# Adding products of zeros on TensorE beside the gated levels, beside attention and at phase ends and beginnings, and moving one query product of the second tile by two half rounds

## The chip, the cores and the metric

One core of one Trainium2 chip runs the kernel. The metric is the device time of one execution in microseconds (us). The engines are named PE (TensorE, the matrix engine; PEld is its weight load), DVE (VectorE), ACT (ScalarE), POOL (GpSimd) and SP (SyncE, which here only starts transfers). TensorE's clock is either 1.2 or 2.4 GHz; the profile gives the granted clock as a share of 2.4 GHz, so 0.5 is the lower level and 1.0 the higher.

## The reference, cut to what matters

256 tokens of width 1024 pass two layers. Layer 0 adds a gated linear attention and then a product-key expert stage, layer 1 adds an attention with forget gates and then an expert stage, and a norm ends it.

```python
# gated linear attention, per chunk of tokens and head
diff = bcum[:, :, :, None, :] - bcum[:, :, None, :, :]
attn = jnp.einsum('bhik,bhjk,bhijk->bhij', qc, kc, jnp.exp(diff))      # causal
# expert stage: 8 heads x 16 experts per token, out of 16384
ids, gates = best 16 of (top 16 keys x top 16 keys) per head, softmax
u = jnp.take(u_tab, idc, axis=0)
a = jax.nn.gelu(jnp.einsum('cd,chkd->chk', xc, u), approximate=False)
vv = jnp.take(v_tab, idc, axis=0)
out = jnp.einsum('chk,chkd->cd', gc * a, vv)
```

Every token needs 128 rows of `u_tab` and 128 rows of `v_tab`, 4 KB each, in each layer.

## The kernel before, in words

The tokens form two tiles of 128. Each tile passes each layer's expert stage, which makes four **phases** (line `PHASES`): layer 0 tile 0 (phase 0), layer 0 tile 1 (phase 1), layer 1 tile 0 (phase 2), layer 1 tile 1 (phase 3). A phase gathers 128 slots; a slot is one row of `u_tab` and one row of `v_tab` for each of the 128 tokens, 512 KB each. Two rings of 8 places hold the rows. A round is 8 slots, a phase 16 rounds or 32 **half rounds** ("halves" here), numbered 0 to 31 in each phase. An even half has slots 0 to 3 of the ring, an odd half slots 4 to 7.

For each half, POOL issues four gathers of `u` (L539) and four of `v` (L553), each as soon as its place in the ring is free. DVE multiplies the four `u` rows with the tokens (L838), ACT makes gelu, weights and one diagonal matrix per slot (L1219, L1224, L1232), and PE adds diagonal times `v` into the accumulator `acc` in PSUM (L1648) and frees the place with a semaphore. Slots 2 and 3 (`VEC_SLOTS`) are added by DVE instead (L848). So PE has two slots in an even half and four in an odd half. A slot is four instructions in the profile, so a PE group of 8 in line L1648 is an even half and one of 16 an odd half.

All the rest of the model is written by hand between these halves, in one order per engine. On PE that order stands at the end of the tensor block: a call `experts(ph, first, last)` runs halves, and other products stand between the calls. In phase 0, between the halves, stand the gated linear attention of tile 1 (its query product "q1", the products `kdec` and `state`, then eight levels `level(1, i)`, one after each of the halves 9 to 16, then `gla_heads(1)`), the output product `wo`, and the routing of the coming phases (`queries` and `scores`; DVE then picks keys and pairs and writes the row numbers that POOL gathers by). In the phases 1 and 2 the keys, values and queries of the forget-gate attention come first, then eight steps of that attention between the halves 12 to 19 (`ATT_AT`), then its output product, a norm and the routing.

Weights come by SP in one list, each block when the block that last had its place has been multiplied. The blocks of "q1" have the places 2 and 3 of `wbuf`, in which the query weights of the next routing step follow.

At the end of a phase `experts_end` closes `acc`, DVE adds it to the residual stream (L874) and `experts_begin` opens it anew; in phases 1 and 2 a norm of the result follows on ACT and DVE, and PE transposes it (`transpose_rows(("kv", b), ...)`) after half 1.

At the very start PE runs `WARM = 12` products of a zero matrix (L1665) until the first norm is ready; then come a transposition (L1471), the low-rank product and the query product (L1488). The zero matrix is 128 by 512 in bf16. Adding its product to an open accumulator changes nothing.

Names and lines that the steps below touch: `WARM` L16; the order of the PSUM pairs in `pair_uses` L165; `level_apply` of DVE L630; ACT's `take_q(1)` L1333; on PE `clear` L1475, `half` L1640 and `experts` L1652, `queries_gla` L1687 and its call for tile 1 L1764, the levels after it, `experts(0, 22, 24)` L1798, `experts(0, 28, HALVES)` L1809, and the loop over the phases 1 and 2 from L1812 with its attention loop L1862.

Of the kernel before, what the change touches and what calls it, by code (L numbers as in the profile page):

```python
# [15 lines left out]
WARM = 12  # L16
# [16 lines left out]
VEC_SLOTS = [2, 3]  # L33
PE_SLOTS = [j for j in range(RING) if j not in VEC_SLOTS]
# [130 lines left out]
def pair_uses():  # L165
# [20 lines left out]
    turn(("route", 0, 0, 1), ("k", 1), ("route", 0, 0, 2), ("q", 1), among=(0, 1))  # L186
    turn("kdec", "state", *[("level", 1, i) for i in range(LEVELS)], among=(0, 1))
# [38 lines left out]
def yoco_kernel(nc, a, out):  # L226
# [9 lines left out]
    with ExitStack() as ctx:  # L236
# [172 lines left out]
        def multiplied(key):  # L409

            return w_used, RELEASE_OF[key] + 1
# [167 lines left out]
        def _(dve):  # L579
# [50 lines left out]
            def level_apply(b, i):  # L630

                m = P >> (i + 1)
                e = scratch[:, (i % 2) * HALF:(i % 2 + 1) * HALF].rearrange("p (n c) -> p n c", c=2 * m)
                x = scratch[:, D + (i % 2) * HALF:D + (i % 2 + 1) * HALF].rearrange("p (n c) -> p n c", c=2 * m)
                kk = qkT[:, b, 1, :, :].rearrange("p h (n c) -> p (h n) c", c=2 * m)
                qq = qkT[:, b, 0, :, :].rearrange("p h (n c) -> p (h n) c", c=2 * m)
                dve.wait_ge(fade_ready, fades(b, i))
                if i >= 2:
                    dve.wait_ge(*full(("level", b, i - 2)))
                nc.vector.tensor_tensor(x[:, :, 0:m], kk[:, :, 0:m], e[:, :, 0:m], ALU.mult)  # L640
                nc.vector.tensor_tensor(x[:, :, m:2 * m], qq[:, :, m:2 * m], e[:, :, m:2 * m], ALU.mult
                                        ).then_inc(faded_ready, 1)
# [10 lines left out]
            def fades(b, i):  # L653

                return b * (LEVELS - 1) + i + 1
# [457 lines left out]
        def _(act):  # L1113
# [217 lines left out]
            experts(0, 5, 6)  # L1331
            act.wait_ge(*multiplied(("q1", 1)))
            take_q(1)  # L1333
            experts(0, 6, 7)
# [8 lines left out]
            for i in range(LEVELS - 1):  # L1343
                experts(0, 8 + i, 9 + i)
                fade(1, i)
# [98 lines left out]
        def _(pe):  # L1444
# [195 lines left out]
            def half(ph, r, q):  # L1640

                for k, j in enumerate(PE_SLOTS):
# [7 lines left out]
                    ins.then_inc(v_free, 1)  # L1650

            def experts(ph, first, last):  # L1652
                in_halves(pe, half, ph, first, last)
# [10 lines left out]
            for i in range(WARM):  # L1664
                nc.tensor.matmul(acc[:, i % 2, :], zeros16[:, 0:P], zeros16[:, :], start=True, stop=True)  # L1665
# [21 lines left out]
            def queries_gla(b, weights):  # L1687
                pair = take(("q", b))
                dst = flat(pair)
                clear(pair[:, 0, :])  # L1690
                for i in range(2):
                    last_product_T(weights, i, x_of(("mix0", b)), lambda m, mm: dst[0:mm, m * P:(m + 1) * P], HALF)
# [3 lines left out]
            queries_gla(0, "q")  # L1696
# [67 lines left out]
            queries_gla(1, "q1")  # L1764
# [16 lines left out]
            experts(0, 7, 9)  # L1781
            for i in range(LEVELS):
                experts(0, 9 + i, 10 + i)
                level(1, i)
            experts(0, 17, 18)
            gla_heads(1)
            experts(0, 18, 19)
# [10 lines left out]
            experts(0, 22, 24)  # L1798
# [10 lines left out]
            experts(0, 28, HALVES)  # L1809
            experts_end(0)  # L1810

            for ph, b in ((1, 0), (2, 1)):  # L1812
                before = PHASES[ph]
                experts_begin(ph)
                experts(ph, 0, 2)
# [46 lines left out]
                for at in range(12, 20):  # L1862
                    attention(b, ATT_AT[b][at])
                    experts(ph, at, at + 1)
# [8 lines left out]
                experts(ph, 22, 23)  # L1873
                experts(ph, 23, 24)
# [10 lines left out]
                experts(ph, 28, HALVES)  # L1885
# [38 lines left out]
```

## Time and profile before

| | |
|---|---|
| median of 3 runs | 1652.01 us (1648.18 to 1653.13) |
| the profiled execution, its own time | 1647.44 us |
| its span, first to last instruction | 1645.7 us |
| mean granted clock of TensorE | 0.882 |
| PE busy | 1257.7 us (76%) |
| DVE busy | 1113.6 us (68%) |
| POOL busy | 1009.2 us (61%) |
| ACT busy | 514.8 us (31%) |
| moved by DMA | 623.57 MB, mean 379 GB/s |

Busy time is that of the engine's instructions, from their start to their end as the profile models it; a matrix product that waits behind another in the pipeline is not told apart from one that runs. The views used below are the page (shares, 40 slices of the span, the chain of work that ended last), the table of stretches (busy time of each engine, granted clock and DMA in a stretch chosen by hand), and the timeline of one engine. A line of the timeline has start, duration, engine, source line, operation, output and inputs, shapes, the number of instructions merged into it, and in brackets the idle time before it with what released it.

### The profile page before, as it was taken

Reading aid. Unit: us, or ns where it says so; the run is one execution under the profiler, and the core shown is the slowest. Engines: PE = TensorE matmul, PEld = TensorE weight load, DVE = VectorE, ACT = ScalarE, POOL = GpSimd, SP = SyncE. Lnnn points to the kernel's source line nnn. Section 1 sums busy time; section 2 is a strip of 40 time slices with the busy share of each in tenths; the row PEclk is TensorE's granted clock in tenths of the full one; section 3 lists DMA queues with packets and bytes.
Section 4 is the critical chain, followed back from the end, with each engine's and each line's share of the span. In section 5 each row is a group of like instructions: output and inputs, shape, how many; then the busy total and the mean of one; then the engine's idle time right before and its main releaser. Section 6 shows DMA issues by size and latency. Waiting matters only on the chain.

```text
span 1645.7 us, 15625 instructions
## 1 busy us (share of the span) xinstructions
PE 1257.7 (76%) x4534; PEld 703.5 (43%) x4560; DVE 1113.6 (68%) x2405; ACT 514.8 (31%) x1398; POOL 1009.2 (61%) x1061
## 2 busy tenths in 40 slices
PE   8988877677855897786896598988888676766664
PEld 6555533343532555543362274744445244322221
DVE  3338777757678756756469758764658879855556
ACT  4222235422223312344213431245322222322222
POOL 3007757765667563675666755566567766777774
PEclk9999998888987898988998799998899888788877
DMA  9349999999999899999999999999899999999997
GB/s 375 83 145 345 416 418 419 418 413 340 415 418 420 308 363 377 417 419 361 390 415 419 418 358 418 419 419 362 300 418 417 419 381 372 388 418 418 419 420 294
DMA packets 186333, 623.57 MB, mean 379 GB/s; under 512 B 25600, under 2 KB 25600, under 8 KB 186256
## 3 DMA queue, kind: packets, MB, share of 16 engines
q0 software_dynamic: 147456, 536.94, 82.1%
q1 hardware_dynamic: 38800, 85.71, 13.7%
q8 instruction: 35, 0.57, 0.1%
q14 instruction: 42, 0.34, 0.1%
HBM read 621.53 MB, written 1.05 MB: 378 GB/s over the span
## 4 chain that ended last, share of the span: by engine, by line
PE 42%; DVE 22%; DMA 18%; issue 7%; ACT 5%; POOL 5%; DVEq 0%; SPq 0%; ACTq 0%
PE acc L1648 22%; DMA u_ring<-in_peer_u,ids 13%; DVE u_ring L838 11%; PE pair L1501 6%; DVE h L848 6%; PE pair L1573 5%; PE pair L1488 5%; POOL v_ring L553 4%; DMA wbuf<-in_peer_w_q 2%; ACT L1219 2%; DMA wbuf<-in_fox_w_o 1%; ACT weights_s L1224 1%; POOL u_ring L539 1%; ACT diag L1232 1%; DVE scratch L702 1%
## 5 line engine op out<-in xcount | busy, mean ns | idle before, releaser
L1648 PE MATMUL acc<-v_ring,diag 128*128 128x512 f32 x1524 | 781.4, 670 | 312.9 <-ACT diag L1232 309.5
L838 DVE SCALAR_TENSOR_TENSOR u_ring<-u_ring,pair 128x1024 f32<-128x1024 f32 x508 | 601.2, 1217 | 219.6 <-DMA u_ring<-in_peer_u,ids 214.9
L553 POOL DMA_INDIRECT v_ring<-in_peer_v,ids x512 | 495.9, 969 | 346.8 <-PE acc L1648 237.6
L539 POOL DMA_INDIRECT u_ring<-in_peer_u,ids x512 | 500.3, 977 | 270.2 <-issue 233.9
L1648 PEld LDWEIGHTS acc<-v_ring,diag 128*128 128x128 f32 x1524 | 320.6, 217 | 721.1 <-issue 582.2
L1219 ACT ACTIVATE gelus<-dots 128x4 f32<-128x4 f32 x128 | 26.5, 207 | 585.5 <-DVE u_ring L838 585.1
L848 DVE SCALAR_TENSOR_TENSOR h<-v_ring,weights_s,h 128x1024 f32<-128x1024 f32 x128 | 164.2, 1283 | 18.0 <-ACT weights_s L1224 11.3
L1232 ACT ACTIVATE diag<-ident,weights_s 128x128 f32<-128x128 f32 x381 | 125.3, 391 | 7.0
L1219 ACT ACT_TABLE_LOAD x56 | 71.8, 1283 | 161.7 <-DVE u_ring L838 161.2
L1573 PE MATMUL pair<-xT,wbuf 128*128 128x128 f32 x896 | 107.9, 283 | 15.1 <-DMA wbuf<-in_peer_w_q 13.2
L1573 PEld LDWEIGHTS pair<-xT,wbuf 128*128 128x128 f32 x896 | 106.9, 199 | 18.7 <-DMA wbuf<-in_peer_w_q 14.7
L1224 ACT ACTIVATE weights_s<-gelus,gates 128x1 f32<-128x1 f32 x512 | 109.1, 283 | 8.7 <-ACT gelus L1219 3.3
L1501 PE MATMUL pair<-wbuf,xT 128*128 128x512 f32 x184 | 82.5, 596 | 7.8 <-DMA wbuf<-in_kv_w 4.5
L698 DVE MAX8 top<-pair 128x8 f32<-128x128 f32 x64 | 15.0, 286 | 61.6 <-PE pair L1590 61.6
L1501 PEld LDWEIGHTS pair<-wbuf,xT 128*128 128x128 f32 x184 | 34.3, 190 | 52.4 <-issue 39.7
L838 DVE DVE_READ_ACCUMULATOR u_ring<-u_ring,pair 128x1 f32 x508 | 41.7, 82 | 0.0
L802 DVE TENSOR_REDUCE neg_max<-pair 128x2 f32<-128x256 f32 (+1 forms) x16 | 8.9, 555 | 46.4 <-PE pair L1603 46.4
L647 DVE COPY_PREDICATED late<-masks,pair 128x512 f32<-128x512 uint8 x16 | 11.6, 724 | 37.5 <-PE pair L1530 37.5
L1488 PE MATMUL pair<-gain,wbuf 128*128 128x128 f32 x256 | 31.4, 285 | 5.4 <-DMA wbuf<-in_fox_w_q 5.4
L1174 ACT ACTIVATE queryT<-pair 128x512 f32<-128x512 f32 x16 | 9.5, 592 | 83.0 <-PE pair L1573 83.0
L1488 PEld LDWEIGHTS pair<-gain,wbuf 128*128 128x128 f32 x256 | 31.0, 201 | 8.3 <-DMA wbuf<-in_fox_w_q 7.0
L691 DVE TENSOR_TENSOR h<-h,pair 128x1024 f32<-128x1024 f32 x4 | 4.9, 1220 | 40.7 <-PE pair L1501 40.7
(199 smaller groups left out, 1058.9 us busy)
## 6 DMA issues: line engine op xcount, KB each, us to landing
wbuf<-in_peer_w_q SPq DMA_DIRECT2D x24, 1024.0 KB, 12.2
wbuf<-in_kv_w SPq DMA_DIRECT2D x10, 1024.0 KB, 9.8
u_ring<-in_peer_u,ids POOLq DMA_INDIRECT x512, 8.7
v_ring<-in_peer_v,ids POOLq DMA_INDIRECT x512, 8.5
wbuf<-in_fox_w_q SPq DMA_DIRECT2D x8, 1024.0 KB, 9.8
wbuf<-in_fox_w_o SPq DMA_DIRECT2D x8, 1024.0 KB, 10.3
wbuf<-in_gla_w_o SPq DMA_DIRECT2D x7, 1024.0 KB, 8.3
wbuf<-in_gla_w_in SPq DMA_DIRECT2D x6, 1024.0 KB, 10.3
```

Of the source, the lines that this page charges most:

```text
L539: pool.indirect_dma_start(u_ring[:, j, :], None, u_rows, bass.IndirectOffsetOnAxis(ap=ids[:, b, at:at + 1], axis=0)).then_inc(u_loaded[j], 16)
L553: pool.indirect_dma_start(v_ring[:, j, :], None, v_rows, bass.IndirectOffsetOnAxis(ap=ids[:, b, at:at + 1], axis=0)).then_inc(v_loaded[j], 16)
L702: ins = nc.vector.match_replace(work[:, g, :], vals[:, g, 0:8], src[:, g, :], LOW)
L838: nc.vector.scalar_tensor_tensor(out=u_ring[:, j, :], in0=u_ring[:, j, :], scalar=1.0, in1=near, op0=ALU.mult, op1=ALU.mult, accum_out=dot ...
L848: nc.vector.scalar_tensor_tensor(out=h[:, b, :], in0=v_ring[:, jv, :], scalar=weights_s[:, jv:jv + 1], in1=h[:, b, :], op0=ALU.mult, op1=A ...
L1219: nc.scalar.activation(gelus[:, s], dots[:, s], ACT.Gelu).then_inc(dots_free, 1)
L1224: ins = nc.scalar.activation(weights_s[:, j:j + 1], gelus[:, j:j + 1], ACT.Copy, scale=gates[:, b, bass.ds(r * RING + (j - ph * SLOTS), 1)])
L1232: nc.scalar.activation(diag[:, k, :], ident[:, :], ACT.Copy, scale=weights_s[:, j:j + 1]).then_inc(diag_ready, 1)
L1488: ins = nc.tensor.matmul(dst(m // P, mm), w[:, k, m:m + mm], x[:, c], start=(n < P and c == 0), stop=last)
L1501: ins = nc.tensor.matmul(dst[:, o, :], x[:, c, :], w[:, k, o * HALF:(o + 1) * HALF], start=(c == 0), stop=(c == KC - 1))
L1573: ins = nc.tensor.matmul(dst[:, 0, m * P:(m + 1) * P], w[:, k, m * P:(m + 1) * P], x[:, c, :], start=False, stop=(c == KC - 1 and m == 3))
L1648: ins = nc.tensor.matmul(acc[:, i, :], diag[:, k, :], v_ring[:, j, i * HALF:(i + 1) * HALF], start=False, stop=False)
```

## The change

`half` gets a count `more` for even and odd halves: after each slot's products PE runs that many products of zeros into `acc`. `FULL = (9, 4)` is 9 after each of the two slots of an even half and 4 after each of the four of an odd half, `SOME = (5, 2)` likewise 5 and 2. `FULL` is given to the halves 22, 23 and 28 to 31 of the phases 0, 1 and 2 and to the halves 0 and 1 of the phases 1 and 2. `SOME` is given to the halves 9 to 18 of phase 0 (beside the levels) and 12 to 19 of the phases 1 and 2 (beside attention). Ahead of `experts_begin` of the phases 1 and 2 stand 20 products of zeros into a free PSUM pair, and `WARM` is 20 instead of 12. Phase 3 gets none. The query product of tile 1 stood between half 4 and half 5 in one piece; now its first part stands after the `state` product ahead of half 7, and its second between half 7 and half 8. ACT takes the result ahead of `fade(1, 0)`, and DVE's first `level_apply` waits for that. The PSUM pairs rotate accordingly.

```diff
 D = 1024
-WARM = 12
+WARM = 20
 KC = D // P
...
 VEC_SLOTS = [2, 3]
+
+FULL, SOME = (9, 4), (5, 2)
 PE_SLOTS = [j for j in range(RING) if j not in VEC_SLOTS]
...
-    turn(("route", 0, 0, 1), ("k", 1), ("route", 0, 0, 2), ("q", 1), among=(0, 1))
-    turn("kdec", "state", *[("level", 1, i) for i in range(LEVELS)], among=(0, 1))
+    turn(("route", 0, 0, 1), ("k", 1), ("route", 0, 0, 2), among=(0, 1))
+    turn("kdec", "state", ("q", 1), *[("level", 1, i) for i in range(LEVELS)], among=(0, 1))
     turn(("o", 1), ("route", 0, 0, 3), ("T", "o0", 1), ("wo", 0, 1), ("T", "ffn0", 1), ("route", 0, 1, 0), ("route", 0, 1, 1),
...
                 dve.wait_ge(fade_ready, fades(b, i))
+                if i == 0:
+                    dve.wait_ge(*freed(("q", b)))
                 if i >= 2:
...
             take_query(0, 0, 2)
-            experts(0, 5, 6)
-            act.wait_ge(*multiplied(("q1", 1)))
-            take_q(1)
-            experts(0, 6, 7)
+            experts(0, 5, 7)
             gate_exp(0, 0, 2)
...
                 experts(0, 8 + i, 9 + i)
+                if i == 0:
+                    act.wait_ge(*multiplied(("q1", 1)))
+                    take_q(1)
                 fade(1, i)
...
-            def half(ph, r, q):
+            def warm(dst, n, start=False):
+
+                for i in range(n):
+                    nc.tensor.matmul(dst[:, i % 2, :], zeros16[:, 0:P], zeros16[:, :], start=start, stop=start)
+
+            def half(ph, r, q, more=(0, 0)):
...
                     ins.then_inc(v_free, 1)
-
-            def experts(ph, first, last):
-                in_halves(pe, half, ph, first, last)
+                    warm(acc, more[q])
+
+            def experts(ph, first, last, more=(0, 0)):
+                in_halves(pe, lambda ph, r, q: half(ph, r, q, more), ph, first, last)
...
             pe.wait_ge(zeros_ready, 1)
-            for i in range(WARM):
-                nc.tensor.matmul(acc[:, i % 2, :], zeros16[:, 0:P], zeros16[:, :], start=True, stop=True)
+            warm(acc, WARM, True)
             pe.wait_ge(consts, 3)
...
-            def queries_gla(b, weights):
-                pair = take(("q", b))
-                dst = flat(pair)
-                clear(pair[:, 0, :])
-                for i in range(2):
+            def queries_gla(b, weights, parts):
+                if 0 in parts:
+                    clear(take(("q", b))[:, 0, :])
+                dst = flat(pair_of(("q", b)))
+                for i in parts:
                     last_product_T(weights, i, x_of(("mix0", b)), lambda m, mm: dst[0:mm, m * P:(m + 1) * P], HALF)
...
             decays(0)
-            queries_gla(0, "q")
+            queries_gla(0, "q", range(2))
             pair = take(("k", 0))
...
             scores(0, 0, 2)
-            queries_gla(1, "q1")
             experts(0, 5, 6)
...
             fills("state", ins)
-            experts(0, 7, 9)
+            queries_gla(1, "q1", [0])
+            experts(0, 7, 8)
+            queries_gla(1, "q1", [1])
+            experts(0, 8, 9)
             for i in range(LEVELS):
-                experts(0, 9 + i, 10 + i)
+                experts(0, 9 + i, 10 + i, SOME)
                 level(1, i)
-            experts(0, 17, 18)
+            experts(0, 17, 18, SOME)
             gla_heads(1)
-            experts(0, 18, 19)
+            experts(0, 18, 19, SOME)
             queries(0, 0, 3)
...
             weight_out(0, 1, (2, 3))
-            experts(0, 22, 24)
+            experts(0, 22, 24, FULL)
             transpose_rows(("ffn0", 1), xn[:, 1, :])
...
             scores(0, 1, 1)
-            experts(0, 28, HALVES)
+            experts(0, 28, HALVES, FULL)
             experts_end(0)
...
                 before = PHASES[ph]
+                pe.wait_ge(*freed(("route", *before, 0)))
+                warm(pair_of(("route", *before, 0)), 20, True)
                 experts_begin(ph)
-                experts(ph, 0, 2)
+                experts(ph, 0, 2, FULL)
                 transpose_rows(("kv", b), rows)
...
                     attention(b, ATT_AT[b][at])
-                    experts(ph, at, at + 1)
+                    experts(ph, at, at + 1, SOME)
                 transpose_rows(("o1", b), rows)
...
                 spread_gain("ffn1", b)
-                experts(ph, 22, 23)
-                experts(ph, 23, 24)
+                experts(ph, 22, 23, FULL)
+                experts(ph, 23, 24, FULL)
                 transpose_rows(("ffn1", b), xn[:, b, :])
...
                 scores(1, b, 1)
-                experts(ph, 28, HALVES)
+                experts(ph, 28, HALVES, FULL)
                 experts_end(ph)
```

## Rows read from the trace of the kernel before

**Rows 1.** The page: slices of the span, and the chain that ended last by engine.
```profile
PEclk9999998888987898988998799998899888788877
...
GB/s 375 83 145 345 416 418 419 418 413 340 415 418 420 308 363 377 417 419 361 390 415 419 418 358 418 419 419 362 300 418 417 419 381 372 388 418 418 419 420 294
...
PE 42%; DVE 22%; DMA 18%; issue 7%; ACT 5%; POOL 5%; DVEq 0%; SPq 0%; ACTq 0%
```

**Rows 2.** Table of stretches: PE, PEld, DVE, ACT, POOL, granted clock, DMA share, GB/s.
```profile
144.00:365.00 221.00, 167.23 (x613) 96.53 (x616) 161.06 (x339) 79.59 (x205) 156.44 (x162) 0.88 1.02 415
...
365.00:395.00 30.00, 18.45 (x39) 7.85 (x38) 29.27 (x82) 7.78 (x20) 13.62 (x14) 0.77 0.86 312
...
540.00:600.00 60.00, 53.66 (x285) 36.98 (x286) 30.24 (x60) 20.26 (x63) 34.56 (x36) 0.94 0.87 304
...
750.00:800.00 50.00, 42.22 (x119) 20.92 (x118) 30.16 (x52) 16.91 (x54) 31.44 (x33) 0.90 0.94 348
...
940.00:965.00 25.00, 19.02 (x100) 12.87 (x100) 14.60 (x26) 14.78 (x45) 13.03 (x14) 0.86 0.87 317
...
1120.00:1195.00 75.00, 64.58 (x210) 33.52 (x209) 40.30 (x70) 27.45 (x76) 45.49 (x48) 0.89 0.89 322
...
1335.00:1350.00 15.00, 14.70 (x83) 10.45 (x82) 10.03 (x15) 2.93 (x10) 10.23 (x11) 1.00 0.91 313
...
198.00:214.00 16.00, 11.08 (x69) 9.77 (x70) 13.80 (x53) 2.53 (x10) 5.14 (x6) 0.89 1.04 416
...
508.50:514.30 5.80, 5.79 (x7) 2.52 (x8) 5.64 (x13) 0.83 (x3) 4.54 (x5) 0.50 1.03 420
```

**Rows 3.** Timeline of PE, 1312 to 1353 us: zeros, an even and an odd half.
```profile
1312.51 0.61 PE L1638 MATMUL acc<-zeros 128*128 128x512 bf16 x2 [1.39 <-DVE h L874]
...
1312.95 3.60 PE L1648 MATMUL acc<-v_ring,diag 128*128 128x512 f32 x8
...
1346.16 7.10 PE L1648 MATMUL acc<-v_ring,diag 128*128 128x512 f32 x16 [0.30 <-PE pair L1573]
```

**Rows 4.** Timeline of PE, the first 16 us.
```profile
1.37 4.91 PE L1665 MATMUL acc<-zeros 128*128 128x512 bf16 x12 [1.37 <-POOL zeros L497]
...
9.14 1.94 PE L1471 MATMUL pair<-ident,rows 128*128 128x128 f32 x8 [2.87 <-DVE rows L606]
...
12.19 3.59 PE L1488 MATMUL pair<-xT,narrow 128*16 128x128 f32 x16 [1.11 <-ACT xT L1142]
```

**Rows 5.** Timeline of PE and POOL, 208 to 215 us.
```profile
208.24 3.84 PE L1488 MATMUL pair<-xn,wbuf 128*128 128x128 f32 x32 [2.35 <-DMA wbuf<-in_gla_w_in]
...
214.07 0.94 POOL L553 DMA_INDIRECT v_ring<-in_peer_v,ids  x1 [9.41 <-PE acc L1648]
```

**Rows 6.** Timeline of PE, then DVE, 332 to 365 us.
```profile
332.53 9.24 PE L1648 MATMUL acc<-v_ring,diag 128*128 128x512 f32 x16 [5.42 <-ACT diag L1232]
...
364.36 0.89 DVE L698 MAX8 top<-pair 128x8 f32<-128x128 f32 x4 [14.01 <-PE pair L1590]
```

**Rows 7.** Timeline of PE at the ends of phases 0 and 1.
```profile
508.51 10.01 PE L1648 MATMUL acc<-v_ring,diag 128*128 128x512 f32 x16 [8.54 <-ACT diag L1232]
...
533.66 9.37 PE L1648 MATMUL acc<-v_ring,diag 128*128 128x512 f32 x16 [9.29 <-ACT diag L1232]
...
549.73 6.43 PE L1648 MATMUL acc<-v_ring,diag 128*128 128x512 f32 x8 [5.82 <-ACT diag L1232]
...
906.17 9.15 PE L1648 MATMUL acc<-v_ring,diag 128*128 128x512 f32 x16 [5.33 <-ACT diag L1232]
...
930.47 8.94 PE L1648 MATMUL acc<-v_ring,diag 128*128 128x512 f32 x16 [9.29 <-ACT diag L1232]
```

**Rows 8.** Timeline of PE beside attention of phase 1, then of phase 2.
```profile
773.97 8.69 PE L1648 MATMUL acc<-v_ring,diag 128*128 128x512 f32 x16 [7.04 <-ACT diag L1232]
...
1113.28 9.69 PE L1648 MATMUL acc<-v_ring,diag 128*128 128x512 f32 x16 [3.32 <-ACT diag L1232]
...
1168.16 9.54 PE L1648 MATMUL acc<-v_ring,diag 128*128 128x512 f32 x16
```

## The prediction

> **What bounds the kernel now.** I read the page's slices first [rows 1]. In most slices the transfers run at 418 to 420 GB/s and never above, so this is their ceiling; there the end is set by bytes, and a faster PE gives nothing. The chain of waits nevertheless gives PE 42% and DMA 18% [rows 1], because it names the last releaser even where the transfers behind it are at their ceiling. So I looked for the stretches where the transfers fall below the ceiling, for only there is time to be won or lost. The table of stretches shows six of them after the start [rows 2]: 365 to 395 us (312 GB/s), 540 to 600 (304), 750 to 800 (348), 940 to 965 (317), 1120 to 1195 (322), 1335 to 1350 (313). The length times the missing share of 419 gives 7.7 + 16.5 + 8.5 + 6.1 + 17.4 + 3.8, some 60 us. In them the rings are not refilled because PE, DVE and ACT are late. From 144 to 365 us, where the levels of tile 1 stand, the transfers run at 415 GB/s with a granted clock of 0.88 [rows 2]. The first slices, too, are below the ceiling (83, 145 GB/s); there PE works through the first tile's products.
>
> Last, the timeline of PE, for the clock. After PE idled 8.54 us, half 31 of phase 0 starts at 508.51 us and the granted clock is 0.50 up to 514.3 us [rows 2, 7]. An odd half takes 7.1 us and an even half 3.6 us at 2.4 GHz [rows 3]; this one took 10.01, so the low clock cost 2.9 us. The other odd halves after idle time cost 1.6 to 2.6 us more than 7.1 [rows 6 to 8]. This is what the change can win, once per half that stands on the path.
>
> **The price of a product of zeros.** Two of them start at 1312.51 us and the next product at 1312.95 [rows 3]: 0.22 us each at 2.4 GHz. Twelve took 4.91 us at the start [rows 4]: 0.41 us at 1.2 GHz. At the higher clock, then, `FULL` makes an odd half 7.1 + 16 x 0.22 = 10.6 us and an even one 3.6 + 18 x 0.22 = 7.6; `SOME` makes them 8.9 and 5.8. The zeros behind the last slot belong to this, since what follows in PE's order waits for them too. An odd half with `FULL` is thus longer than the 8.9 to 10.0 us that the low clock makes of it today, and one with `SOME` gains only where today's takes over 8.9. An even half mostly stands ahead of idle time (5 to 9 us before the odd half that follows [rows 7]), which hides its zeros; where PE runs without a pause they are paid.
>
> The Trainium skill (TensorE: Matmul & The Clock Gate, section Back-to-back issue gap) gives about 0.13 us per product of 512 columns in a sustained stream. By that the eleven odd halves below would be cheaper by 0.09 us per zero, an estimate of 1.4 us per half with `FULL` and 0.7 with `SOME`, and the sum would come out at some -4.5 us. The row of two zeros [rows 3] differs from it, and the measurement decides.
>
> **The change part by part.**
>
> Start. PE is the chain from 1.4 to 16 us and nearly throughout the first tile. The transposition took 1.94 us and the low-rank product 3.59 us, behind 2.87 us of idle time after the zeros [rows 4]. At the higher clock both would take half, 2.8 us less. Eight more zeros cost 8 x 0.22 to 8 x 0.41 = 1.8 to 3.3 us, of which 2.87 are idle today. Bounds: -2.8, +0.5. I take **-2.2**, nearer the gain, as the zeros leave hardly a pause there.
>
> q1. PE waits in it for its second block (2.35 us), half 5 runs behind it, and POOL waits 9.41 us for half 5's places [rows 5]. The move takes this away. But the transfers run at 416 GB/s from 198 to 214 us [rows 2]: the queue was long enough. Bounds: -9.4 (if the stall is paid later) and +1 (its halves now delay half 7 and half 8 instead). The two weight blocks behind q1 in SP's list, those of the fourth routing step of tile 0, come two half rounds later too, far ahead of their use after half 18. DVE's new wait is for an ACT copy that stands directly ahead of the `fade` that DVE waits for anyway; queued behind it are DVE's level products and next dots. I take **0**: cover is the ceiling of the transfers; without it, the 9.4.
>
> Levels. Ten halves with `SOME`; those up to half 16 lie under the ceiling: **0**. Half 17 and half 18 stand on the way to the routing for which DVE waits 14.01 us at 364.36 [rows 6], ahead of the first of the six stretches. Half 17 goes from 9.24 to 8.9 (-0.3) if the clock holds, half 18 is followed by work without pause (+2.2). A start of half 17 that is earlier, thanks to the halves before, takes something back: **+1.0**, bounds -1.5 and +3.5 (zeros at the low clock).
>
> End of phase 0. Half 31 goes from 10.01 to 10.6 (+0.6), and the sum of the residual waits for it. The 20 zeros (4.4 us) and half 0 with its zeros fit into the 9.29 us before half 1 [rows 7]. Half 1 goes from 9.37 to 10.6 (+1.2), and the transposition for the keys stands behind it. Then PE idles 5.82 us, which no zero fills, so the even half at 549.73 still takes some 6.4 [rows 7]. **+1.8**, bounds -2.8 (that half at 3.6) and +5 (both odd halves also start low).
>
> End of phase 1. 9.15 to 10.6 and 8.94 to 10.6 [rows 7]: +3.1; and half 31 starts late, since the zeros of the halves 29 and 30 (7.5 us) exceed the 5.33 us of idle time before it: +0.7. **+3.8**, bounds 0 and +6.5. End of phase 2: the same pattern without the second half, **+1.5**, bounds 0 and +3.
>
> Attention of phase 1. Halves 15, 17 and 19 stand on the path; the last took 8.69 us after 7.04 us idle [rows 8]. The zeros of the even half before shorten that to 4.8, and halves started low after 5.3 us [rows 7]. So 8.9 if the clock holds (+0.2), up to 10.7 if not: **+2.0** for the three, bounds 0 and +6.
>
> Attention of phase 2. Three halves like that at 1113.28 us (9.69 after 3.32 us idle [rows 8]); the even half's zeros leave 1.1 us of pause, so the clock holds: 3 x -0.8 = -2.4. Half 19 (9.54) comes after a pause that stays long: 8.9 plus some 1.8, +1.2. **-1.2**, bounds -4 and +1.
>
> The halves 22 and 23 and the halves 28 to 30 lie under the ceiling: 0.
>
> Sum: -2.2 + 0 + 1.0 + 1.8 + 3.8 + 1.5 + 2.0 - 1.2 = **+6.7 us**. The profiled execution's own time is 1647.4 us with a span of 1645.7; it would become 1654.1. It lies 4.6 us under the median of 1652.0, which would become 1658.7. Some of that 4.6 may be where the clock happened to fall, which the sum has counted in, so I take **1657 us**.
>
> **Rivals.**
>
> A, the clock holds (faster). Place: the pauses of 4 to 6 us that remain before the odd halves beside attention and after half 1. If the zeros before them keep 2.4 GHz through the pause, half 2 falls to 3.6 twice (-5.6), attention of phase 1 costs 0.6, that of phase 2 gives -3, the start -2.8, and the ends and the levels keep some +6: about -5, so 1647. It decides from the point where a pause of 5.8 us [rows 7] no longer brings the low clock. Against it: 5.33 us did [rows 7]. 0.20.
>
> B, the stall at 214 us is real (same). If the longer queue pays later, -9.4 + 6.7: 1649. Against it: 416 GB/s [rows 2]. 0.10.
>
> C, the zeros lie beside work everywhere but at the start and in attention of phase 2 (same): -3.4, so 1649. For it: the transfers are at the ceiling most of the time. 0.17.
>
> D, a zero costs less than its row because it overlaps its neighbours. At half the price, 0.11 us, five odd halves with `FULL` cost 1.8 us less each and six with `SOME` 0.9: -14 + 6.7, so 1645. Against it: the row of two zeros [rows 3]. 0.05. The Trainium skill's figure named above points this way; the row decides.
>
> E, the zeros themselves run at 1.2 GHz (the change does not do what it says): an odd half that starts low takes 1.6 to 2.9 us more than the forecast; over some six of them +11: 1668. For it: the pauses stay. 0.10.
>
> The forecast has 0.38, with a range of its own of 1651 to 1664.
>
> **How the numbers follow.** A measurement of this kernel can tell some 0.3% (5 us) from no change. Forecast: 0.30 slower, 0.08 same. E: slower. A: 0.16 faster, 0.04 same. B: 0.05 faster, 0.05 same. C: 0.02 faster, 0.13 same, 0.02 slower. D: 0.03 faster, 0.02 same. Together 0.26 faster, 0.32 same, 0.42 slower. The range of 1640 to 1668 takes in A to E and leaves out a stall paid in full together with A.
>
> **What would show it.** Right: odd halves with `FULL` near 10.6 us and with `SOME` near 8.9; the transposition at the start near 1.0 us and the low-rank product near 1.8; no 9.41 us wait of POOL near 214 us, and yet 415 GB/s or so from 144 to 365 us; the even half after half 1 still over 6 us; the stretches at the ends of phases 0 and 1 longer, that of phase 2's attention shorter. Wrong: a mean granted clock near 1.0 beside attention of phase 1, an even half 2 of 3.6 us, or a total under 1647 us.

## The result, and the profile after

The changed kernel takes 1680.33 us (median of 4 runs, 1677.1 to 1680.52) against 1650.38 us before (4 runs): a ratio of 1.0186, with a 95% interval of 1.0171 to 1.0201. That is 30 us slower, where 1657 us, some 5 us slower, was forecast, in a range of 1640 to 1668. The sign was right, the size was not.

The page of the changed kernel, in the lines that answer to [rows 1]:

```profile
PEclk9999988898989899998999999999999988787777
...
GB/s 372 95 127 369 415 418 419 360 395 316 416 418 417 292 357 407 418 419 311 379 416 402 393 339 418 419 419 353 291 418 417 380 373 375 386 405 398 420 420 299
```

The clock did rise: the mean granted clock is 0.908 against 0.882, and of the 14 slices that stood at 7 or 8 ahead of phase 3 (the first 31) eight stand at 9. Yet the transfers fell: the slices of 360, 395 and 316 GB/s stand where 418, 413 and 340 were. The stretches that answer to [rows 2] (the same gathers, by POOL's count, so later by what had been lost until then), with columns as there:

```profile
144.00:375.00 231.00, 188.44 (x706) 105.04 (x706) 161.11 (x339) 79.75 (x206) 159.22 (x162) 0.90 1.01 401
375.00:405.00 30.00, 18.25 (x38) 7.92 (x38) 29.27 (x83) 7.79 (x20) 13.81 (x14) 0.83 0.78 276
553.00:613.00 60.00, 53.86 (x291) 37.14 (x290) 27.89 (x53) 20.26 (x63) 33.04 (x35) 0.94 0.84 291
761.00:815.00 54.00, 46.55 (x140) 23.13 (x141) 30.21 (x52) 19.16 (x60) 31.56 (x34) 0.89 0.88 313
962.00:988.00 26.00, 20.16 (x105) 13.49 (x104) 14.26 (x24) 14.79 (x45) 12.26 (x14) 0.87 0.82 277
1143.00:1220.00 77.00, 70.90 (x254) 36.63 (x253) 40.39 (x70) 29.59 (x84) 45.53 (x49) 0.96 0.89 318
1366.00:1380.00 14.00, 13.70 (x80) 9.98 (x79) 9.57 (x15) 2.97 (x11) 10.24 (x11) 1.00 0.86 295
```

From 144 us to the routing, 401 GB/s over 231 us stand where 415 over 221 us stood. By length times the missing share of 419 that is 9.9 us lost against 2.1. The six short stretches lose 10.2 + 18.3 + 13.7 + 8.8 + 18.6 + 4.1, some 74 us against 60. Together that is some 22 of the 33 us between the two profiled spans.

**A ledger from POOL.** Every kernel here issues the same 1024 gathers in the same order, so the last gather of a half round is a mark that can be compared. In POOL's timeline of before the one that ends half 7 of phase 0 is:

```profile
219.22 0.94 POOL L553 DMA_INDIRECT v_ring<-in_peer_v,ids  x1 [0.78 <-PE acc L1648]
```

and in that of the changed kernel:

```profile
208.64 0.93 POOL L555 DMA_INDIRECT v_ring<-in_peer_v,ids  x1 [0.30 <-issue]
```

The difference of the two starts, -10.6 us, is one entry of this table. It holds the start in before, and for five kernels the difference from it in us (e1, e6, e7 and e10 are the experiments below).

| phase | half | before | changed | e1, move alone | e6, even zeros | e7, odd zeros | e10, pauses |
|---|---|---|---|---|---|---|---|
| 0 | 5 | 186.68 | +0.2 | +1.1 | +0.7 | -0.3 | -1.4 |
| 0 | 7 | 219.22 | -10.6 | -8.6 | -8.9 | -8.9 | -10.9 |
| 0 | 13 | 280.76 | +0.2 | -0.9 | -1.2 | -0.7 | -3.4 |
| 0 | 21 | 363.70 | +9.8 | -1.1 | +0.4 | +7.2 | -3.3 |
| 1 | 4 | 558.91 | +13.2 | -1.1 | -1.2 | +12.4 | -8.1 |
| 1 | 12 | 673.71 | +11.1 | -2.9 | -0.2 | +10.3 | -8.6 |
| 1 | 21 | 782.92 | +16.8 | -1.5 | +1.7 | +18.7 | -10.1 |
| 2 | 4 | 955.08 | +22.7 | -1.2 | -1.7 | +25.8 | -14.2 |
| 2 | 12 | 1062.75 | +22.9 | -1.3 | -1.8 | +26.3 | -15.9 |
| 2 | 21 | 1177.98 | +25.3 | -1.1 | -6.9 | +31.3 | -19.3 |
| 3 | 4 | 1347.05 | +30.1 | -1.3 | -8.6 | +35.5 | -20.9 |
| 3 | 31 | 1627.09 | +32.6 | -1.2 | -10.6 | +35.3 | -22.8 |

In the changed kernel's column nearly all of the 33 us between the two profiled spans arises beside the levels (from -10.6 to +9.8), at the three phase ends (+3.4, +5.9, +4.8) and beside attention (+5.7, +2.4). The lead of 10.6 us at half 7 is no part of the gain or the loss: e1, which only has the move, loses it as well. Each column is one execution, so an entry is good to some 3 us: beside the attention of phase 1, where e9 below has the same code as the changed kernel, its delay grows by 8.4 us and the changed kernel's by 5.7.

POOL's list of waits says who held it back: places of `v` that PE had not freed, in total us, number of waits and the longest, before:

```profile
POOL v_ring L553 <- PE acc L1648: 237.6, 179, 18.8
```

and in the changed kernel:

```profile
POOL v_ring L555 <- PE acc L1657: 268.8, 186, 16.6
```

The difference is 31.2 us, the size of the loss.

**Why zeros beside the levels are paid in full.** This is the chain of waits of one round there in before (start, duration, what), from the odd half 11 to the next:

```profile
271.40 9.09 PE acc L1648 x16
280.49 0.91 PE pair L1530 x8
...
281.42 0.74 DVE late L647
...
283.41 1.21 DVE h L848
...
285.92 3.52 DVE u_ring L838 x6
...
292.46 2.05 PE acc L1648 x2
```

The odd half, the level product behind it, DVE's copy of that, its sums over `v`, the next dots queued behind these, ACT, and the next odd half: a closed chain of 21.06 us from 271.40 to 292.46. The same round in the changed kernel:

```profile
270.08 3.75 PE acc L1657 x4
273.83 0.85 PE acc L1647 x2
274.68 1.72 PE acc L1657 x4
...
281.13 0.91 PE pair L1534 x8
...
282.06 0.74 DVE late L651
...
284.06 1.21 DVE h L852
...
286.57 3.18 DVE u_ring L842 x5
...
293.11 2.04 PE acc L1657 x2
```

It takes 23.03 us, 1.97 more. PE's part went from 9.09 to 11.05 us, 1.96 more; all the rest kept its length. The odd half was to take 8.9; it took 11.05, because its first slot still ran at the low clock (3.75 us at a granted clock of 0.50, against 1.72 for the second) and so, in the main, did the first two zeros (0.85 us at 0.57).

Over four rounds, from the start of half 9 to that of half 17, the stretch before and in the changed kernel, with the columns of [rows 2]:

```profile
249.76:332.53 82.77, 57.07 (x161) 28.73 (x161) 60.94 (x104) 38.71 (x86) 61.09 (x65) 0.83 1.02 417
```

```profile
247.50:338.90 91.40, 74.14 (x232) 36.02 (x233) 61.31 (x104) 38.70 (x86) 60.16 (x62) 0.87 1.00 388
```

That is 8.6 us more; the 32 zeros of its four odd halves are 7.0 us at 0.22 each.

How much room did the transfers leave? In phase 3, where nothing but gathers is left, two odd halves of before follow each other at the transfers' own pace, 19.97 us (418 GB/s):

```profile
1513.96 12.48 PE L1648 MATMUL acc<-v_ring,diag 128*128 128x512 f32 x24 [7.75 <-ACT diag L1232]
1533.93 2.08 PE L1648 MATMUL acc<-v_ring,diag 128*128 128x512 f32 x2 [7.49 <-ACT diag L1232]
```

So a round of 21.06 us beside the levels was already longer than its gathers need. Of the 92 MB that the 415 GB/s moved in 221 us, POOL's 162 gathers of that stretch [rows 2] are 85; the rest are weights and gathers issued before. With these the transfers stood at 419 GB/s in the round of 21.06 us, and still at 420 in the changed kernel's round of 23.03; only in the next two rounds did they fall to 366 and 349, where before had 420 and 410. No step of either chain above waits for a transfer. So the high rate said that enough had been issued, and not that there was room for zeros.

**Other steps of the forecast in the trace.** The start is as forecast, 1.06 and 1.92 us where 1.94 and 3.59 stood [rows 4]:

```profile
9.05 1.06 PE L1475 MATMUL pair<-ident,rows 128*128 128x128 f32 x8 [1.46 <-DVE rows L608]
11.23 1.92 PE L1492 MATMUL pair<-xT,narrow 128*16 128x128 f32 x16 [1.11 <-ACT xT L1146]
```

The end of phase 0 is not. The first slot of half 31, the products that close it, the 20 zeros, the first slot of half 1, the transposition behind it, and half 2:

```profile
518.61 1.98 PE L1657 MATMUL acc<-v_ring,diag 128*128 128x512 f32 x4 [2.60 <-ACT diag L1236]
...
529.04 0.59 PE L1668 MATMUL acc<-zeros 128*128 128x512 bf16 x2
529.47 4.48 PE L1647 MATMUL pair<-zeros 128*128 128x512 bf16 x20
...
544.34 3.58 PE L1657 MATMUL acc<-v_ring,diag 128*128 128x512 f32 x4 [2.64 <-ACT diag L1236]
...
556.37 1.04 PE L1475 MATMUL pair<-ident,rows 128*128 128x128 f32 x8
563.24 6.09 PE L1657 MATMUL acc<-v_ring,diag 128*128 128x512 f32 x8 [5.84 <-ACT diag L1236]
```

Half 31 takes 10.4 us with its zeros (518.61 to 529.04), as forecast, and half 2 still 6.09 after an idle 5.84, as forecast. But half 1 takes 12.0 us (544.34 to 556.37), not 10.6: despite 20 zeros and 18 more in half 0 a pause of 2.64 us was left, and the first slot took 3.58 us.

### The profile page after: what moved, and what is told of

Read it like the earlier page. It is cut to its first block, busy times and chain, and to the rows that moved or that the text cites. A ratio compares the mean times of both kernels' runs of the same rounds, so it can differ in the third digit from the quotient of the medians.

```text
span 1678.7 us, 16964 instructions
## 1 busy us (share of the span) xinstructions
PE 1387.2 (83%) x5216; PEld 762.7 (45%) x5216; DVE 1114.5 (66%) x2405; ACT 514.7 (31%) x1398; POOL 1016.5 (61%) x1061
## 4 chain that ended last, share of the span: by engine, by line
PE 47%; DVE 23%; DMA 15%; issue 6%; ACT 5%; POOL 4%; DVEq 0%; SPq 0%; ACTq 0%
PE acc L1657 22%; DVE u_ring L842 10%; DMA u_ring<-in_peer_u,ids 10%; PE pair L1505 6%; DVE h L852 6%; PE pair L1577 5%; PE pair L1492 4%; PE acc L1647 4%; POOL v_ring L555 3%; DMA wbuf<-in_peer_w_q 2%; ACT L1223 1%; DMA wbuf<-in_fox_w_o 1%; ACT weights_s L1228 1%; POOL u_ring L541 1%; DVE scratch L706 1%
## 5 line engine op out<-in xcount | busy, mean ns | idle before, releaser
L555 POOL DMA_INDIRECT v_ring<-in_peer_v,ids x512 | 505.2, 987 | 371.9 <-PE acc L1657 268.8
L1657 PEld LDWEIGHTS acc<-v_ring,diag 128*128 128x128 f32 x1524 | 313.0, 212 | 587.5 <-issue 471.6
L1647 PE MATMUL acc<-zeros 128*128 128x512 bf16 x628 | 166.3, 392 | 1.4 <-POOL zeros L499 1.4
L1647 PEld LDWEIGHTS acc<-zeros 128*128 128x128 bf16 x628 | 63.4, 101 | 135.1 <-issue 95.5
L651 DVE COPY_PREDICATED late<-masks,pair 128x512 f32<-128x512 uint8 x16 | 11.6, 725 | 42.5 <-PE pair L1534 42.5
## 6 DMA issues: line engine op xcount, KB each, us to landing
wbuf<-in_gla_w_in SPq DMA_DIRECT2D x6, 1024.0 KB, 10.9
```

Source lines behind the costliest of these rows:

```text
L555: pool.indirect_dma_start(v_ring[:, j, :], None, v_rows, bass.IndirectOffsetOnAxis(ap=ids[:, b, at:at + 1], axis=0)).then_inc(v_loaded[j], 16)
L1647: nc.tensor.matmul(dst[:, i % 2, :], zeros16[:, 0:P], zeros16[:, :], start=start, stop=start)
L1657: ins = nc.tensor.matmul(acc[:, i, :], diag[:, k, :], v_ring[:, j, i * HALF:(i + 1) * HALF], start=False, stop=False)
```

## The experiments

All are versions of the changed kernel; ratios are to the kernel before on the same chip. Differences between runs on different chips, where the kernel before took 1648.5 to 1650.4 us, are good to some 4 us.

**e1: the moved product alone.**

```diff
-WARM = 20
+WARM = 12
...
-                experts(0, 9 + i, 10 + i, SOME)
+                experts(0, 9 + i, 10 + i)
...
-                pe.wait_ge(*freed(("route", *before, 0)))
-                warm(pair_of(("route", *before, 0)), 20, True)
```

and so on: no call of `experts` has `SOME` or `FULL` any more.

> The moved query product alone: no product of zeros beyond those of before, 12 at the start. Theory Q (POOL's lead is of no use, since the transfers are at their ceiling of 419 GB/s in that stretch): POOL is again 10.5 us ahead of before when it issues half 7's last gather, and the lead is gone by half 21; the time stays at 1650, at most 2 us less. Rival Q' (the lead is kept as time won, and the level zeros ate it in the changed kernel): 1642 or less. Rival Q'' (the move itself brought part of the 30 us): 1655 or more.

Measured: 1648.64 us, ratio 0.9996 (0.9985 to 1.0008). POOL's wait of 9.41 us [rows 5] is gone and POOL is 8.6 us ahead at half 7, but only 1.1 at half 21. Theory Q holds: this wait of 9 us, which ends where the transfers are at their ceiling, was worth nothing that these runs can tell.

**e2, e3, e4: the changed kernel without one group of zeros each.** Beside the levels (e2, with halves 17 and 18), beside attention (e3), at ends and beginnings (e4: halves 22, 23, 28 to 31, 0 and 1 and the 20 zeros). One edit of each:

```diff
-                experts(0, 9 + i, 10 + i, SOME)
+                experts(0, 9 + i, 10 + i)
...
-                    experts(ph, at, at + 1, SOME)
+                    experts(ph, at, at + 1)
...
-                experts(ph, 28, HALVES, FULL)
+                experts(ph, 28, HALVES)
```

> The changed kernel without the zeros beside the levels (halves 9 to 18 of phase 0). In the changed kernel POOL's last gather of half 21 comes 9.8 us later than before, that of half 7 came 10.6 us earlier. Theory (the zeros stand on the loop from PE's freed place over POOL's issue to the next dots, and what POOL loses it doesn't get back): the time falls by about 10, to 1670; with Q' of the run beside it by 18 to 20, to 1661. Rival (the stretch lies under the ceiling of the transfers, as forecast): within 3 us of the changed kernel, 1677 to 1681.

> The changed kernel without the zeros beside attention (halves 12 to 19 of the phases 1 and 2). Theory, by POOL's issue times of the changed kernel against before: from half 12 to half 21 the delay grows by 5.7 us in phase 1 and by 2.4 us in phase 2, so the time falls by 8, to 1672. Rival (the forecast's 0.8 us for both, the rest being work that is late for another reason): within 2 us of the changed kernel.

> The changed kernel without the zeros on the halves 22, 23 and 28 to 31 and without those at the beginnings (20 and the halves 0 and 1). Theory, by POOL's issue times: from half 22 to half 4 of the next phase the delay grows by 3.4, 5.9 and 5.1 us at the ends of the phases 0, 1 and 2, so the time falls by 14, to 1666. Rival (the ends cost what the forecast said, 7 us, and the zeros of the halves 22, 23 and 28 to 30 nothing): 1673.

Measured: 1668.73, 1670.74 and 1664.36 us, that is 11.6, 9.6 and 16.0 less than the changed kernel. By the ratios it is 10.7, 8.3 and 14.9, each to some 4. Each lies near the value read from POOL's times (10, 8 and 14) and far from the forecast's 1.0, 0.8 and 7.1. Together they are 34 us by the ratios; the changed kernel is 31 above e1, which also lacks the eight more zeros of the start, forecast at -2.2. So the three losses add up, as far as the noise lets one tell.

**e5: where in the half the zeros lie.** The same number, all behind the last slot:

```diff
                     ins.then_inc(v_free, 1)
-                    warm(acc, more[q])
+                warm(acc, more[q] * (2 if q == 0 else 4))
```

> The changed kernel with the same number of zeros per half, but all behind the half's last slot, so that no place of that half is freed later (FULL 18 behind an even and 16 behind an odd half, SOME 10 and 8). Theory S (the loss comes from the places that PE frees later, slot by slot, for which POOL waited 31 us more than before): over half of the 30 us come back, 1664 or less. Rival P (the loss is the zeros' own time, which stands ahead of whatever PE does next, wherever in the half they lie): 1674 or more.

Measured: 1679.17 us, 1.2 less than the changed kernel. Theory S falls. POOL's waits for PE show the loss, but they don't make it: with every place of the half freed before its zeros the loss stays, and so do the waits (279.3 us in all in the profiled execution, which at 1687.38 us was the longest of the five). What e5 and the changed kernel share is that PE's next work is late by the zeros.

**e6 and e7: zeros in even halves alone, in odd halves alone.**

```diff
-FULL, SOME = (9, 4), (5, 2)
+FULL, SOME = (9, 0), (5, 0)
```

(e7: `(0, 4), (0, 2)`.)

> The changed kernel with zeros in the even halves alone (FULL 9 and 0, SOME 5 and 0 per slot). If the pause ahead of the odd half hides them, as forecast, and they start the odd half at the higher clock: 1650 to 1655. If they cost what they take, as the odd ones do: about half of the 30 us, 1662 to 1668.

> The changed kernel with zeros in the odd halves alone (0 and 4, 0 and 2 per slot). If the even ones are hidden, nearly the whole loss stays: 1672 to 1680; if both kinds cost alike, 1662 to 1668. With the run of even zeros, the two losses show whether they add up to 30 us.

Measured: e6 1634.91 us, ratio 0.9906 (0.9889 to 0.9924); e7 1684.05, ratio 1.0202 (1.0174 to 1.0230). This is the sharpest pair of the study. Both keep the moved product, the 20 zeros at the start and the 20 ahead of `experts_begin`. With the even zeros the kernel is 15 us under before, better than expected; with the odd ones it is 34 over, and the absence of the odd ones is worth 45 (1680.33 to 1634.91). There are 280 of them (11 odd halves with 16, 13 with 8), 61.6 us at 0.22 each, so three quarters of their own time lands in the total. Of the even ones (328, some 72 us) little is paid, since they mostly lie in the pause ahead of the odd half.

They don't bring the clock everywhere. Beside the levels pauses of 3.3 to 6.7 us are left in e6, and the odd halves 9 to 17 take 8.59 to 9.91 us where they took 8.65 to 9.66 before; by the ledger that stretch wins nothing (half 13 to half 21: 1.6 us lost). The gain stands at the phase ends (1.6, 3.4 and 1.7 us) and beside the attention of phase 2 (5.1), where two odd halves took 7.11 us after pauses of 1.16 and 1.17.

**e8: zeros in pauses of phase ends and beginnings alone**, with 20 at the start and none inside a half:

```diff
-            experts(0, 28, HALVES)
+            experts(0, 28, 31)
+            warm(acc, 18)
+            experts(0, 31, HALVES)
...
-                experts(ph, 0, 2)
+                experts(ph, 0, 1)
+                warm(acc, 28)
+                experts(ph, 1, 2)
                 transpose_rows(("kv", b), rows)
+                warm(acc, 16)
```

> The moved query product and 20 zeros at the start; beyond these zeros only in the pauses of phase ends and beginnings: 18 behind half 30 of the phases 0, 1 and 2, 28 behind half 0 and 16 behind the transposition after half 1 of the phases 1 and 2 (4.0, 6.2 and 3.5 us at the higher clock, in pauses of 5.3 to 8.5, 9.3 and 5.8 us). If the low clock of half 31, half 1 and half 2 was on the path: they go from 9 to 10, 9 and 6.3 us to 7.1, 7.1 and 3.6, some 12 to 14 us in all, 1636 to 1642. If that time is given back behind them (the ceiling of the transfers, or a later wait): 1647 to 1651.

Measured: 1634.59 us, ratio 0.9913 (0.9897 to 0.9930); a little under the lower of the two ranges, so most of the low clock's time there was on the path. PE's timeline of e8 at the end of phase 0 (half 31, half 1):

```profile
507.06 9.88 PE L1657 MATMUL acc<-v_ring,diag 128*128 128x512 f32 x16 [3.40 <-ACT diag L1236]
...
532.08 8.80 PE L1657 MATMUL acc<-v_ring,diag 128*128 128x512 f32 x16 [3.23 <-ACT diag L1236]
```

and at the end of phase 1 (half 31, half 1, half 2):

```profile
901.32 7.11 PE L1657 MATMUL acc<-v_ring,diag 128*128 128x512 f32 x16 [1.38 <-ACT diag L1236]
...
923.55 7.11 PE L1657 MATMUL acc<-v_ring,diag 128*128 128x512 f32 x16 [3.23 <-ACT diag L1236]
...
937.36 3.67 PE L1657 MATMUL acc<-v_ring,diag 128*128 128x512 f32 x8 [2.37 <-ACT diag L1236]
```

Where PE's pause was short the halves run at full clock: 7.11 for half 31 against 9.15 [rows 7], 3.67 for half 2 against 6.2 or 6.4. Half 1 follows the same pause of 3.23 us in both phases, and took 8.80 us once and 7.11 the other time.

**e9: the halves that the forecast put at nothing.** The changed kernel without zeros on the halves 22, 23 and 28 to 30:

```diff
-            experts(0, 22, 24, FULL)
+            experts(0, 22, 24)
...
-            experts(0, 28, HALVES, FULL)
+            experts(0, 28, 31)
+            experts(0, 31, HALVES, FULL)
```

> The changed kernel without the zeros on the halves 22, 23 and 28 to 30 of the phases 0, 1 and 2; those on half 31 and at the beginnings stay. The forecast put these five halves at nothing, under the ceiling of the transfers: 1677 to 1681. If the odd halves 23 and 29 cost their zeros wherever they stand (six of them at 3.5 us, some of it given back by the even ones): 10 us or more less, 1660 to 1671.

Measured: 1682.36 us, 2.0 more than the changed kernel, within the spread of its runs (1677.36 to 1685.72). The 0 holds as a sum; its terms need not be 0. Without the zeros of half 30, half 31 of phase 0 starts low after 7.80 us of pause, and its own zeros run low too:

```profile
519.07 3.75 PE L1657 MATMUL acc<-v_ring,diag 128*128 128x512 f32 x4 [7.80 <-ACT diag L1236]
522.62 1.88 PE L1647 MATMUL acc<-zeros 128*128 128x512 bf16 x4
```

It takes 13.0 us (519.07 to 532.07) instead of 10.4. By POOL's times from half 21 to half 4 of the next phase, the zeros of these five halves win 3.0 and 1.0 us at the ends of the phases 0 and 1 and cost 2.6 at that of phase 2, none of it more than the uncertainty of an entry. Which of the five cost and which give back was not tried apart. By difference the 16 us of e4 belong to half 31 and the beginnings.

**e12: the level zeros by themselves.** Two zeros after each slot of the odd halves 9 to 15 of phase 0, on top of e1:

```diff
-FULL, SOME = (9, 4), (5, 2)
+FULL, SOME = (9, 4), (0, 2)
...
-                experts(0, 9 + i, 10 + i)
+                experts(0, 9 + i, 10 + i, SOME)
                 level(1, i)
```

> The moved query product and nothing else but two zeros after each slot of the odd halves 9, 11, 13 and 15 of phase 0, beside the levels: 32 zeros, 7.0 us of them at the higher clock. Theory (in that stretch a round is a closed chain, odd half, level product, DVE's copy, its sums and dots, ACT, next odd half, of 21.06 us before and 23.03 in the changed kernel, and the transfers' 20.0 us of a round hide next to nothing): 6 to 8 us more than the moved product alone, 1654 to 1657. Rival (the stretch is at the ceiling of the transfers and the zeros alone don't lengthen it; the loss of the changed kernel needs the other zeros too): 1647 to 1651.

Measured: 1658.39 us, ratio 1.0047 (1.0032 to 1.0063); by the two ratios 0.51% or 8.4 us more than e1, 5 to 12 by their intervals. The theory holds, a little over its upper end, and the rival falls. The chain of one round shows why 1.76 us of zeros per round cost more:

```profile
272.74 3.75 PE acc L1657 x4
276.49 0.85 PE acc L1647 x2
277.35 2.42 PE acc L1657 x4
...
284.50 0.91 PE pair L1534 x8
...
296.47 2.04 PE acc L1657 x2
```

The odd half takes 11.76 us against 9.09: the first two zeros run low, and the second slot (2.42) partly. The round is 23.73 us.

**e11 and e10: attention, and the best version.** e11 is e1 with 12 zeros behind each even half beside attention; e10 is e8 with more zeros in the pauses, those of e11, and one more pause:

```diff
                     experts(ph, at, at + 1)
+                    if at % 2 == 0:
+                        warm(acc, 12)
...
-            experts(3, 0, 3)
+            experts(3, 0, 1)
+            warm(acc, 36)
+            experts(3, 1, 3)
```

> The moved query product and 12 zeros behind the even halves 12 to 18 of the phases 1 and 2, beside attention; no others, and 12 at the start. From POOL's issue times of the run with even zeros alone (1.9 us lost from half 12 to half 21 of phase 1, 5.2 won in phase 2, where the pauses before were shorter): 1644 to 1647. If the pauses are too long to be closed by 12: 1648 to 1651.

> Zeros in pauses alone, more of them than in the run with 18, 28 and 16: 24 behind half 30, 36 behind half 0 (of phase 3 too), 20 behind the transposition after half 1, and 12 behind the even halves 12 to 18 of the phases 1 and 2, beside attention. The theory that each odd half that starts after a shorter pause gains where no zeros stand in its own way: a further 4 to 8 us off 1634.6, 1627 to 1631. If the rest of the path gives that back: 1632 to 1636. If the longer rows of zeros reach past the pause: 1637 or more.

Measured: e11 1642.39 us, ratio 0.9957 (0.9940 to 0.9975), and e10 1623.82 us, ratio 0.9846 (0.9819 to 0.9872), both a little better than expected. By POOL's times e11's gain stands beside the attention of phase 2 alone (6.2 us from half 12 to half 21), where two odd halves took 7.11 us after pauses of 0.73 and 0.74. Beside that of phase 1 the odd halves 15, 17 and 19 still took 8.8 to 8.9, and nothing was won. e10 is the fastest kernel here, 25 us under before. Its zeros after half 0 and its halves 1 and 2 in phase 2:

```profile
909.44 7.93 PE L1647 MATMUL acc<-zeros 128*128 128x512 bf16 x36
918.89 7.11 PE L1657 MATMUL acc<-v_ring,diag 128*128 128x512 f32 x16 [1.51 <-ACT diag L1236]
...
932.70 3.67 PE L1657 MATMUL acc<-v_ring,diag 128*128 128x512 f32 x8 [1.52 <-ACT diag L1236]
```

and an odd half beside the attention of phase 2, 7.11 us against 9.69 with 3.32 us of pause [rows 8]:

```profile
1099.63 7.11 PE L1657 MATMUL acc<-v_ring,diag 128*128 128x512 f32 x16 [0.73 <-ACT diag L1236]
```

The stretches that answer to those from 540, 750, 940, 1120 and 1335 us in [rows 2]:

```profile
530.00:590.00 60.00, 57.62 (x307) 38.62 (x308) 35.86 (x66) 21.45 (x67) 36.74 (x37) 1.00 0.92 344
740.00:790.00 50.00, 44.82 (x130) 21.82 (x129) 30.20 (x52) 16.64 (x52) 31.43 (x33) 0.93 0.96 359
931.00:955.00 24.00, 22.48 (x129) 15.78 (x129) 16.15 (x25) 10.59 (x30) 16.70 (x17) 1.00 1.03 412
1101.00:1170.00 69.00, 63.76 (x228) 33.50 (x227) 42.31 (x75) 30.94 (x83) 43.26 (x46) 0.95 0.92 346
1316.00:1330.00 14.00, 13.70 (x77) 9.71 (x76) 8.59 (x15) 4.21 (x17) 10.63 (x12) 1.00 0.98 381
```

344, 359, 412, 346 and 381 GB/s stand against 304, 348, 317, 322 and 313. What the zeros behind half 0 of phase 3 give was not tried alone: half 1 ran at full clock there in e10 and not in e8, yet from half 1 to half 4 of phase 3 POOL gained 2.9 us in both.

## Why the prediction was wrong in size

**What failed.** Chiefly the step "those up to half 16 lie under the ceiling: 0". It took a high rate of transfers for a margin. The round there was a closed chain of 21.06 us through PE, DVE and ACT, against 19.97 for its gathers, so time added to its odd half is added to the round. From half 9 to half 17, where the forecast had 0, the changed kernel took 8.6 us more. The level term as a whole was +1.0 with a bound of +3.5; its removal gave 11.6 (e2; 10.7 by the ratios), four of its odd halves alone 8.4 (e12). The table of rates did not show this, with 419 and 420 GB/s in the two rounds compared above; the chain of waits from one round to the next did.

The second failing step is "`SOME` makes them 8.9" and "Half 1 goes from 9.37 to 10.6": the size of an odd half with zeros was taken at full clock throughout. The pauses shrank, from 9.29 to 2.64 us before half 1, but stayed long enough that several odd halves began at the low clock and paid their zeros besides: 11.05 us beside the levels, 12.0 for half 1. Beside the attention of phase 2, where "the clock holds" was forecast, the first slots of the halves 13, 15 and 17 took 3.75, 3.62 and 1.95 us after pauses of 3.38, 1.16 and 1.17, so it held once. This is rival E's mechanism, in part: the first slots and the first zeros ran low, the later zeros at 0.22. With it the ends cost 16.0 (14.9 by the ratios) for +7.1 and attention 9.6 (8.3) for +0.8.

**Term by term.** The entries of the ledger are good to some 3 us. Start, -2.2: held, as far as can be told. The product behind the low-rank one starts at 13.51 us, against 16.14 before. The last gather of half 5 comes on average 2.2 us earlier in the ten kernels with 20 zeros (185.3 to 187.4 us) than in the four with 12 (186.7 to 189.7), but in the changed kernel's own profile it stands at +0.2. The forecast put the twelve zeros that took 4.91 us [rows 4] at 1.2 GHz; the profile has a granted clock of 1.00 there, so that row does not show the level. The price itself shows again in the two zeros above that took 0.85 us at 0.57. q1, 0: held (e1). End of phase 0, +1.8: +3.4 by the ledger, inside its bounds. End of phase 1, +3.8: +5.9, inside. End of phase 2, +1.5: +4.8, over its bound of 3. Attention of phase 1, +2.0: +5.7, just inside its bound of 6; of phase 2, -1.2: +2.4, over its bound of 1. What that term missed is shown by e10: with zeros behind the even halves alone the odd half there takes 7.11 us, not 8.9. Halves 22, 23 and 28 to 30, 0: held as a sum (e9).

**The rivals.** A (the clock holds through the pauses that remain) falls: half 2 still took 6.09 us after a pause of 5.84. The gain that it counted on comes where zeros leave little of the pause and none stand in the odd half: e8 and e6 give 15 us, some 13 beside the start's 2. Beside the levels and the attention of phase 1 it did not come even so (e6, e11). B falls with e1. C (zeros beside other work) falls with e2 to e4. D (cheaper zeros) falls: 20 in a row took 4.48 us and 36 took 7.93, 0.22 each. The figure of 0.13 us per product of 512 columns in a sustained stream in the Trainium skill (TensorE: Matmul & The Clock Gate, section Back-to-back issue gap) is not what these rows show. E comes nearest among them, with 16 of the 30 us.

What the forecast weighed in each odd half was the low clock's 1.6 to 2.9 us against zeros of 1.8 or 3.5. It did not ask the better question: which zeros bring the clock, and which only lengthen the chain. The even half's zeros, in the pause, did the first where they left little of it; the odd half's do the second, since they come after the half has begun.

## What to carry to other kernels

Work put in to keep TensorE's clock up belongs in a pause that ends in a wait for somebody else, enough of it to leave little of the pause, and not into the instruction run that closes the chain: here the same kind of product left the kernel 15 us under before on one side of a wait and 34 over on the other. Before calling a stretch "bound by transfers", follow the chain of waits from one round to the next and compare its length with the transfers' time per round; here, at 21.06 against 19.97 us for the gathers, next to nothing was free. And mark the same instruction of an in-order queue in both traces: the difference of its starts, half by half, is a ledger of where time goes.

## What was not expected of the hardware

The same pause of PE, 3.23 us after 28 zeros, was followed by an odd half of 8.80 us in one phase and of 7.11 in the next of the same execution (e8); in the changed kernel pauses of 2.60 and 2.64 us were followed by first slots of 1.98 and 3.58 us. Beside the attention of phase 2 half 15 began with a first slot of 3.62 us in the changed kernel and took 7.11 us as a whole in e6, after the same pause of 1.16 us. In these rows a pause alone doesn't say what clock the next half gets, and what else decides was not tried. And half 31 began low in phase 0 of e8, after 18 zeros and 3.40 us of pause (9.88 us).
